# Products of decays with keys and queries moved from GpSimd to VectorE in a hybrid attention step on eight cores

## The chip, the cores and the metric

The kernel runs on the 8 cores of one Trainium2 chip; every core executes the same program on its own share of the inputs. The metric is the device time of the slowest core in microseconds (us). Engines are named as in the profile: PE is TensorE (PEld its weight loads), DVE is VectorE, ACT is ScalarE, POOL is GpSimd, SP is SyncE, which issues most transfers.

## The reference, cut to what matters

One layer of a streaming encoder is computed for a prompt of 2048 frames and for 32 new frames of a running stream: an input projection, eight heads of forgetting attention (FoX), four heads of gated linear attention (GLA), an output projection and a SwiGLU. The change concerns the products inside GLA. For a chunk of tokens, with `g` the log decays of each key channel:

```python
b = jnp.cumsum(g, axis=1)
o_inter = jnp.einsum('blhk,bhkv->blhv', qf * jnp.exp(b), S)
diff = b[:, :, None] - b[:, None, :]
decay = jnp.exp(jnp.where(tri, diff, -jnp.inf))
A = jnp.einsum('bthk,bshk,btshk->bhts', qf, kf, decay)
o_intra = jnp.einsum('bhts,bshv->bthv', A, vf)
k_dec = kf * jnp.exp(b_last[:, None] - b)
S_new = jnp.exp(b_last)[..., None] * S + jnp.einsum('blhk,blhv->bhkv', k_dec, vf)
```

The decay between two tokens of a chunk is split by levels (halves of 64, 32, 16 and 8 tokens, and a diagonal part within 8 tokens), so that each level's part of `A` is a matmul of decayed queries with decayed keys. "Decayed keys" are exponentials times keys; for the diagonal part they are multiplied by the query as well.

## The kernel before, in words

The program has three stages, each with its own buffers, and a barrier of all engines between them: `project` (input projection), `attend` (both kinds of attention) and `merge_and_ffn` (output projection and SwiGLU). The change is in `attend`.

`attend` is one software pipeline of 59 steps, written out by hand: each engine runs `for step in range(NSTEP)` and at each step does what tables of step numbers give it. FoX has 48 slots of scores (8 heads of 6 chunks of 512 keys), one per step:

- PE `score(n)` makes the scores of slot n at step n; two banks of PSUM hold them, so it waits until DVE has taken slot n-2.
- DVE `peak(n)` (L1227) copies them to SBUF with their maximum, in the same step.
- ACT `exp(e)` runs four steps later, PE `turn(m)` (L1508, transposes) seven steps later, ACT `take_turned(m)` (L1109) copies the transposes, and PE `times_v` (L1522) is one step behind that. `turn(m)` waits for the copy of slot m-1.
- At the steps that leave 2 when divided by 6, from step 14 on, a head ends: DVE takes its output (`take`, L1240), inverts the sums and scales it (`norm`, L1256), which waits for PE's `rows_of` (L1532). At steps 2, 8, 14 and so on DVE also makes the low part of the next head's queries (`low_q`, L1214).

GLA goes along in the same steps. Tokens are handled in 9 groups: group 0 is the 32 new frames, groups 1 to 8 are 256 prompt tokens each. Groups 0 and 1 are prepared ahead of the loop. For group g of 2 to 8, `PREP_AT` puts three parts at steps 6g-9, 6g-7 and 6g-5, which leave 3, 5 and 1 when divided by 6:

- DVE `arguments(g, part)` writes the arguments of the exponentials to `ex` (L1276 to L1305). They stand behind `peak` in the step.
- ACT `exps(g, part)` takes them through Exp into `kx` (L1119, 128 partitions of 1024 elements: two levels), behind that step's `exp` and `take_turned`.
- POOL `decayed(g, part)` multiplies `kx` by the keys in place (L1066, 128x1024); after part 2 it multiplies the diagonal level, 128x512, by the queries (L1070). It tells `kx_step` and `kx_ready`.
- DVE `queries(g)` (L1322) makes the decayed queries one step of preparation later.

`kx_ready` of group g is waited for by PE's `scores` of its two chunks at steps 6g+3 and 6g+6, and by SP's `load_gates(g + 2)`, which loads `kr` and `bs` for the group after next. `kx` has three buffers, `kr` and `bs` two.

The cached rows of the 32 new frames fill the first steps: at odd steps up to 15 DVE runs a scan of 512 elements (`sum_suffix`, L1358), at even steps 2 to 18 it adds scores and takes maxima (`bias`, L1369 and L1375). Every third step from step 6 is a tick: DVE `weigh` (L1332, L1336) at its start, and `update` (L1348) in the step after it.

Ahead of the loop POOL fills memory with constants; the last of these, `qx[:, 2]`, stands behind the products of groups 0 and 1. DVE does, in this order: `arguments(0)`, `arguments(1, 0)` and `(1, 1)`, `queries(0)`, `low_q(0)`, the output gate (L1409, L1412), `arguments(1, 2)`, `low_q(1)`, `queries(1)`.

Of the kernel before, what the change touches and what calls it, by code (L numbers as in the profile page):

```python
# [19 lines left out]
ALU = mybir.AluOpType  # L20
# [3 lines left out]
NCORES = 8  # L24
P = 128
# [23 lines left out]
OP = SEQ // NCORES  # L49
# [33 lines left out]
def fill_identity(pool, ident, filled, value):  # L83

    pool.memset(ident[:], 0.0).then_inc(filled, 1)
    pool.wait_ge(filled, value + 1)
    pool.affine_select(out=ident[:], in_=ident[:], compare_op=ALU.not_equal, fill=1.0, base=0,
                       pattern=[[-1, P]], channel_multiplier=1).then_inc(filled, 1)
# [647 lines left out]
L_DIAG, L_END, NEX = NLV, NLV + 1, NLV + 2  # L736
# [3 lines left out]
GRP = 256  # L740
# [3 lines left out]
GBUF = 3  # L744
PARTS = 3
KINDS = [slice(0, 2), slice(2, 4), slice(4, NEX)]
# [11 lines left out]
def tick_at(t):  # L758
    return TICK0 + 3 * t
# [3 lines left out]
PREP_AT = {tick_at(2 * g - 5) + 2 * i: (g, i) for g in range(2, NGROUP) for i in range(PARTS)}  # L763
# [8 lines left out]
NSTEP = tick_at(NCHUNK) + 2  # L772
# [9 lines left out]
def attend(nc, d):  # L782
    with ExitStack() as ctx:
# [43 lines left out]
        q = sb("q_l", [P, 2, OWN])  # L827
        kr = sb("kr", [P, 2, 2, GRP])
# [5 lines left out]
        kx = sb("kx", [P, GBUF, NEX, 2, GRP])  # L834
# [34 lines left out]
        zeroed, c_in = sem("zeroed"), sem("cl_in")  # L869
        g_in, gv_in = [sem("gl_in0"), sem("gl_in1")], [sem("gv_in0"), sem("gv_in1")]  # L870
        st_in, r_in = sem("st_in"), sem("r_in")
        pick_done, args, diag_arg, args_set, k_exp, q_exp = (
            sem("pick_done"), sem("args"), sem("diag_arg"), sem("args_set"), sem("k_exp"), sem("q_exp"))
        kx_step, q_ready, kx_ready = sem("kx_step"), sem("q_ready"), sem("kx_ready")
# [8 lines left out]
        def tokens(g):  # L883

            return (GRP * (g - 1), GRP) if g else (SEQ, NEW)
# [9 lines left out]
        def last_chunk(g):  # L895
            return GCH * g
# [19 lines left out]
        def eighths(ap):  # L916
            return ap.rearrange("p g (m e) -> p g m e", e=NCORES)
# [122 lines left out]
        @block.gpsimd  # L1040
        def _(pool):
            fill_identity(pool, ident, filled, 0)
            pool.wait_ge(filled, 2)
            pool.tensor_copy(ident16[:], ident[:]).then_inc(filled, 1)
            pool.memset(ones[:], 1.0).then_inc(filled, 1)
            pool.tensor_tensor(fold[:], ident[:, 0:P // 2], ident[:, P // 2:P], ALU.add).then_inc(fold_set, 1)
            pool.memset(sel[:], 0.0).then_inc(filled, 1)
            pool.memset(qblk[:], 0.0).then_inc(filled, 1)
            pool.wait_ge(filled, 6)
            pool.memset(sel[0:GK, 0], 1.0).then_inc(filled, 1)  # L1050
            pool.wait_ge(filled, 7)
            pool.memset(sel[GK:P, 1], 1.0).then_inc(filled, 1)
            pool.wait_ge(filled, 8)
            pool.memset(qx[:, 0], 0.0).then_inc(filled, 1)
            pool.memset(qx[:, 1], 0.0).then_inc(filled, 1)
            pool.memset(eps[:], EPS).then_inc(filled, 1)
            pool.memset(st[:, 1], 0.0).then_inc(filled, 1)
            pool.memset(s[:], 0.0).then_inc(filled, 1)

            def decayed(g, part):  # L1060

                b, kbuf, (tok, n) = g % 2, g % GBUF, tokens(g)
                m, q0 = n // NCORES, (OP if g == 0 else (GRP // NCORES) * (g - 1))
                pool.wait_ge(k_exp, PARTS * g + part + 1)
                x = kx[:, kbuf, KINDS[part], :, 0:n]
                pool.tensor_tensor(x, x, kr[:, b:b + 1, :, 0:n].to_broadcast([P, 2, 2, n]), ALU.mult).then_inc(kx_step, 1)  # L1066
                if part == PARTS - 1:
                    pool.wait_ge(kx_step, PARTS * (g + 1))
                    x = eighths(kx[:, kbuf, L_DIAG, :, 0:n])
                    pool.tensor_tensor(x, x, q[:, :, q0:q0 + m].unsqueeze(3).to_broadcast([P, 2, m, NCORES]), ALU.mult).then_inc(kx_ready, 1)  # L1070

            pool.wait_ge(c_in, 48)
            for g in range(2):
                for part in range(PARTS):
                    decayed(g, part)
            pool.memset(qx[:, 2], 0.0).then_inc(filled, 1)
            for step in range(NSTEP):
                if step in PREP_AT:
                    decayed(*PREP_AT[step])

        @block.scalar
        def _(act):
# [127 lines left out]
        def _(dve):  # L1210
            def low_q(h):
                b = h % 2
                dve.wait_ge(q_hi, h + 1)
                dve.tensor_tensor(qb[0:HD, b], qraw[0:HD, b], qa[0:HD, b].bitcast(F32), ALU.subtract).then_inc(q_lo, 1)  # L1214
# [44 lines left out]
            def arguments(g, part):  # L1259
# [28 lines left out]
                else:  # L1288
# [15 lines left out]
                    dve.wait_ge(diag_arg, g + 1)  # L1304
                    dve.tensor_scalar(ex[:, L_DIAG, :, 0:n], ex[:, L_DIAG, :, 0:n], 0.0, None, ALU.min).then_inc(args_set, 1)  # L1305

            def queries(g):
                kbuf, (tok, n) = g % GBUF, tokens(g)
                m, q0 = n // NCORES, (OP if g == 0 else (GRP // NCORES) * (g - 1))
                dve.wait_ge(q_exp, g + 1)  # L1310
                if g == 2:
                    dve.wait_ge(filled, 14)
                if g >= GBUF:
                    c = last_chunk(g - GBUF) + 1
                    dve.wait_ge(l_done, c)
                    dve.wait_ge(out_done, c)
                w = min(m, CQ)
                for e in range(2):
                    half = slice(e * GK, (e + 1) * GK)
                    for cc in range(m // w):  # L1320
                        own = slice(cc * w, (cc + 1) * w)
                        last = dve.tensor_tensor(qx[half, kbuf, :, :, cc, e, 0:w],  # L1322
                                                 q[half, :, q0 + cc * w:q0 + (cc + 1) * w].unsqueeze(1).to_broadcast([GK, NQX, 2, w]),
                                                 eq[half, :, :, own], ALU.mult)
                last.then_inc(q_ready, 1)
# [78 lines left out]
            dve.wait_ge(filled, 13)  # L1404
            dve.memset(s[:, 0:1], 0.0).then_inc(suffix, 1)
            queries(0)
            low_q(0)
            dve.wait_ge(sig, 1)
            dve.tensor_scalar(gn[:], gn[:], GK ** -0.5, None, ALU.mult).then_inc(gate, 1)  # L1409
# [4 lines left out]
            arguments(1, 2)  # L1414
            low_q(1)
            queries(1)
            for step in range(NSTEP):
                n, e, m, v, h, i = fox_at(step)
                if i == 0 and h is not None:
# [9 lines left out]
                    norm(h)  # L1429
                if step % NFC == 2 and 2 <= step // NFC + 1 < HEADS:  # L1430
                    low_q(step // NFC + 1)
                if step in PREP_AT:
                    arguments(*PREP_AT[step])
                if step in QUERIES_AT:
                    queries(QUERIES_AT[step])
# [17 lines left out]
                if SVALUE_AT.get(step - 3) == NCC:  # L1453
                    dve.wait_ge(so_turned, 1)
                    for e in range(2):
                        rows = slice(e * HD, (e + 1) * HD)
                        x = ps[rows, B_SA, P:2 * P].rearrange("p (k r) -> p k r", k=HEADS // 2)[:, :, e * ON:(e + 1) * ON]
# [624 lines left out]
```

## Time and profile before

| | us |
|---|---|
| median of 3 runs | 1060.13 |
| lowest and highest run | 1056.35, 1062.33 |
| the profiled execution | 1055.69 |
| its span on the slowest core (core 4) | 1054.1 |
| spans of the other cores | 1038.6 to 1053.6 |
| PE busy over the span | 852.3 |
| DVE busy | 485.7 |
| ACT busy | 367.1 |
| POOL busy | 245.2 |

The profile covers one execution; all rows below are of core 4. Its page gives busy times over the whole span, which mixes three stages with different limits: from about 505 to 775 us the core is in `attend`. A line number is that of the kernel before. In a timeline a row gives the start, the duration, the engine and the instruction, and in brackets how long the engine stood idle ahead of it and who ended that.

### The profile page before, as it was taken

What the parts mean: (1) busy time and instruction counts of PE and PEld (TensorE: products, weight loads), DVE (VectorE), ACT (ScalarE), POOL (GpSimd) and SP (SyncE); (2) the same over time, 40 slices, a digit from 0 to 9 for tenths busy, and PEclk for the clock granted to TensorE, in tenths of its full rate; (3) what the DMA queues carried; (4) which work ended last, traced back from release to release, by engine and by line L of the source; (5) the groups of instructions that cost most, each with busy time, mean ns of one, the idle gap of its engine ahead of it and who ended that gap; (6) DMA issues with size and microseconds to landing.
All of it is one profiled execution on the core that took longest, in us unless ns stands there. A gap on an engine that the chain in (4) does not pass through costs nothing. (4 is left out here: it accounts for less than half of the span.)

```text
span 1054.1 us, 16311 instructions; the slowest of 8 cores (1038.6 to 1054.1 us)
## 1 busy us (share of the span) xinstructions
PE 852.3 (81%) x5563; PEld 689.0 (65%) x5563; DVE 485.7 (46%) x815; ACT 367.1 (35%) x643; POOL 245.2 (23%) x118
## 2 busy tenths in 40 slices
PE   0699999899999999980248868877764799999995
PEld 0597687678767867870014445554544699999994
DVE  2841363561454137101748745456323367777322
ACT  2432221430341134111115455454533354445331
POOL 2460011110030012012413322222003234444430
PEclk9999999999999999995559888898886999999998
DMA  8203134311422362419897654790018435556611
GB/s 277 93 6 121 47 120 150 92 60 51 160 71 72 123 167 85 147 43 199 164 282 199 202 118 109 214 226 21 29 32 282 158 104 181 186 180 228 192 53 41
DMA packets 62031, 139.29 MB, mean 132 GB/s; under 512 B 11872, under 2 KB 30576, under 8 KB 57040
## 3 DMA queue, kind: packets, MB, share of 16 engines
q1 hardware_dynamic: 59488, 127.59, 41.4%
q10 hardware_dynamic: 2464, 10.66, 3.1%
q8 instruction: 47, 0.77, 0.3%
q14 instruction: 32, 0.26, 0.1%
HBM read 108.88 MB, written 29.35 MB: 131 GB/s over the span
## 5 line engine op out<-in xcount | busy, mean ns | idle before, releaser
L1938 PE MATMUL ps_ffn<-h,wsp_n 128*128 128x260 f32 x1056 | 130.3, 287 | 4.3 <-DVE h L1885 4.2
L1938 PEld LDWEIGHTS ps_ffn<-h,wsp_n 128*128 128x128 f32 x1056 | 129.8, 191 | 5.4 <-issue 5.2
L1764 POOL TENSOR_TENSOR wsp_n<-wraw_n,wsp_n 128x1024 fp32r<-128x1024 f32 (+1 forms) x34 | 90.8, 2672 | 141.9 <-ACT wsp_n L1806 141.9
L697 PE MATMUL ps_project<-h_high,w_high 128*128 128x512 f32 (+2 forms) x320 | 118.6, 371 | 2.0 <-POOL h_low L385 2.0
L697 PE MATMUL ps_project<-h_high,w_low 128*128 128x512 f32 (+2 forms) x320 | 117.1, 366 | 0.0
L697 PE MATMUL ps_project<-h_low,w_high 128*128 128x512 f32 (+2 forms) x320 | 116.7, 365 | 0.0
L385 POOL TENSOR_TENSOR h_low<-x_raw,h_high 128x2048 fp32r<-128x2048 f32 (+2 forms) x10 | 42.5, 4249 | 296.1 <-ACT h_high L425 296.1
L697 PE MATMUL ps_project<-w_high,h_high 128*128 128x512 f32 (+1 forms) x272 | 107.2, 394 | 0.0
L697 PE MATMUL ps_project<-w_low,h_high 128*128 128x512 f32 (+1 forms) x272 | 106.2, 390 | 0.0
L697 PE MATMUL ps_project<-w_high,h_low 128*128 128x512 f32 (+1 forms) x272 | 106.1, 390 | 0.0
L1066 POOL TENSOR_TENSOR kx<-kx,kr 128x1024 f32<-128x1024 f32 (+1 forms) x27 | 59.7, 2214 | 188.4 <-ACT kx L1119 188.4
L1806 ACT ACTIVATE wsp_n<-wraw_n 128x1024 fp32r<-128x1024 f32 (+1 forms) x68 | 76.9, 1133 | 53.0 <-PE ps_ffn L1938 52.8
L1490 PE MATMUL ps_attend<-ka,qa 128*128 128x512 f32 x48 | 26.3, 549 | 60.8 <-DVE qb L1214 36.3
L697 PEld LDWEIGHTS ps_project<-h_high,w_high 128*128 128x128 f32 x320 | 68.1, 213 | 10.6 <-issue 2.3
L697 PEld LDWEIGHTS ps_project<-h_low,w_high 128*128 128x128 f32 x320 | 68.2, 213 | 7.9
L697 PEld LDWEIGHTS ps_project<-h_high,w_low 128*128 128x128 f32 x320 | 68.1, 213 | 8.0
L1764 DVE TENSOR_TENSOR wsp_n<-wraw_n,wsp_n 128x1024 fp32r<-128x1024 f32 (+1 forms) x34 | 45.7, 1347 | 56.3 <-ACT wsp_n L1806 56.3
L1938 PE MATMUL ps_ffn<-a,wsp_n 128*128 128x260 f32 x528 | 65.7, 285 | 0.0
L1938 PEld LDWEIGHTS ps_ffn<-a,wsp_n 128*128 128x128 f32 x528 | 64.3, 189 | 0.4
L697 PEld LDWEIGHTS ps_project<-w_high,h_high 128*128 128x128 f32 (+1 forms) x272 | 49.8, 183 | 17.8 <-issue 6.1
L541 DVE TENSOR_REDUCE ssum<-x_square 128x256 f32<-128x2048 f32 (+2 forms) x10 | 34.4, 3443 | 57.4 <-ACT x_square L414 57.4
L1867 DVE TENSOR_TENSOR a<-act_in,a 128x260 fp32r<-128x260 f32 x22 | 50.7, 2306 | 17.7 <-ACT a L1840 17.1
(203 smaller groups left out, 1356.5 us busy)
## 6 DMA issues: line engine op xcount, KB each, us to landing
w_raw<-in_w_in SPq DMA_DIRECT2D x24, 512.0 KB, 13.0
wraw_n<-in_w_gate SPq DMA_DIRECT2D x22, 512.0 KB, 3.3
wraw_n<-in_w_up SPq DMA_DIRECT2D x22, 512.0 KB, 4.4
wraw_n<-in_w_down SPq DMA_DIRECT2D x16, 704.0 KB, 5.1
x_raw<-in_x_all ACTq DMA_DIRECT2D x8, 1024.0 KB, 8.9
cache<-in_cache_k SPq DMA_DIRECT2D x8, 1024.0 KB, 12.9
cache<-in_cache_v SPq DMA_DIRECT2D x8, 1024.0 KB, 8.0
out_new_kT<-stage SPq DMA_DIRECT2D x16, 256.0 KB, 3.0
```

The lines of the kernel that those rows point to most:

```text
L385: pool.tensor_tensor(xs_view(i, h_ring[LO]), xs_view(i, x_raw), xs_view(i, h_high).bitcast(F32), ALU.subtract).then_inc(h_lo, 1)
L541: dve.tensor_reduce(ssum[:, i % 2, 0:n], xs_view(i, x_square).rearrange("p k t -> p t k"), AX.X, ALU.add).then_inc(summed, 1)
L697: last = pe.matmul(out, lhs, rhs, start=k == 0 and m == 0, stop=k == KD - 1 and m == 2)
L1066: pool.tensor_tensor(x, x, kr[:, b:b + 1, :, 0:n].to_broadcast([P, 2, 2, n]), ALU.mult).then_inc(kx_step, 1)
L1490: pe.matmul(out, qa[:, b, rows], ka[:, b, cols], start=True, stop=False)
L1764: return e.tensor_tensor(wsp[:, t % SPLIT, LO, 0:k], wraw[:, t % RAW, 0:k], wsp[:, t % SPLIT, HI, 0:k].bitcast(F32), ALU.subtract)
L1806: act.activation(wsp[:, t % SPLIT, HI, 0:k], wraw[:, t % RAW, 0:k], ACT.Copy).then_inc(w_hi, 1)
L1867: dve.tensor_tensor(a2[:, LO, n], act_in[:, n % 2], a2[:, HI, n].bitcast(F32), ALU.subtract).then_inc(a_lo, 1)
L1938: last = pe.matmul(bank(t), wsp[:, t % SPLIT, w, k], rhs, start=i == 0 and k == 0 and m == 0, stop=(kind != "down" or i == 1) and k == dep ...
```

## The change

`decayed` becomes a function of DVE, with the same instructions, waits and semaphores. POOL keeps its fills, and the one of `qx[:, 2]` now waits for nothing. Ahead of the loop DVE makes the products of group 0 behind `queries(0)` and those of group 1 behind `queries(1)`. In the loop each part's products come one step behind its exponentials, at steps that leave 4, 0 and 2 when divided by 6: behind `peak`, `update`, `norm` and `low_q`, ahead of `bias` and of the next step's work.

```diff
@@ block.gpsimd
             pool.memset(s[:], 0.0).then_inc(filled, 1)
 
-            def decayed(g, part):
-
-                b, kbuf, (tok, n) = g % 2, g % GBUF, tokens(g)
-                m, q0 = n // NCORES, (OP if g == 0 else (GRP // NCORES) * (g - 1))
-                pool.wait_ge(k_exp, PARTS * g + part + 1)
-                x = kx[:, kbuf, KINDS[part], :, 0:n]
-                pool.tensor_tensor(x, x, kr[:, b:b + 1, :, 0:n].to_broadcast([P, 2, 2, n]), ALU.mult).then_inc(kx_step, 1)
-                if part == PARTS - 1:
-                    pool.wait_ge(kx_step, PARTS * (g + 1))
-                    x = eighths(kx[:, kbuf, L_DIAG, :, 0:n])
-                    pool.tensor_tensor(x, x, q[:, :, q0:q0 + m].unsqueeze(3).to_broadcast([P, 2, m, NCORES]), ALU.mult).then_inc(kx_ready, 1)
-
-            pool.wait_ge(c_in, 48)
-            for g in range(2):
-                for part in range(PARTS):
-                    decayed(g, part)
             pool.memset(qx[:, 2], 0.0).then_inc(filled, 1)
-            for step in range(NSTEP):
-                if step in PREP_AT:
-                    decayed(*PREP_AT[step])
@@ block.vector
+            def decayed(g, part):
+
+                b, kbuf, (tok, n) = g % 2, g % GBUF, tokens(g)
+                m, q0 = n // NCORES, (OP if g == 0 else (GRP // NCORES) * (g - 1))
+                dve.wait_ge(k_exp, PARTS * g + part + 1)
+                x = kx[:, kbuf, KINDS[part], :, 0:n]
+                dve.tensor_tensor(x, x, kr[:, b:b + 1, :, 0:n].to_broadcast([P, 2, 2, n]), ALU.mult).then_inc(kx_step, 1)
+                if part == PARTS - 1:
+                    dve.wait_ge(kx_step, PARTS * (g + 1))
+                    x = eighths(kx[:, kbuf, L_DIAG, :, 0:n])
+                    dve.tensor_tensor(x, x, q[:, :, q0:q0 + m].unsqueeze(3).to_broadcast([P, 2, m, NCORES]), ALU.mult).then_inc(kx_ready, 1)
...
             queries(0)
+            for part in range(PARTS):
+                decayed(0, part)
             low_q(0)
...
             queries(1)
+            for part in range(PARTS):
+                decayed(1, part)
             for step in range(NSTEP):
...
                 if step % NFC == 2 and 2 <= step // NFC + 1 < HEADS:
                     low_q(step // NFC + 1)
+                if step - 1 in PREP_AT:
+                    decayed(*PREP_AT[step - 1])
                 if step in PREP_AT:
                     arguments(*PREP_AT[step])
```

On DVE, the piece of steps 10 and 11 reads as follows before the change: `peak`, `update`, `bias`, and then the next step's `peak` and `arguments(3, 1)`.

```order
L1227 TENSOR_SCALAR pexp,tops<-ps_attend 128x512
L1348 SCALAR_TENSOR_TENSOR st<-st,eend,ps_attend 128x128 x2
L1369 TENSOR_TENSOR s<-ps_attend,s 128x512
L1375 TENSOR_REDUCE stops<-s 128x1
L1227 TENSOR_SCALAR pexp,tops<-ps_attend 128x512
L1234 TENSOR_REDUCE ntop<-tops 128x1
L1276 TENSOR_TENSOR ex<-bs 128x16x16
L1276 TENSOR_TENSOR ex<-bs 128x32x8
```

And with the change (line numbers are those of the changed kernel):

```order
L1208 TENSOR_SCALAR pexp,tops<-ps_attend 128x512
L1341 SCALAR_TENSOR_TENSOR st<-st,eend,ps_attend 128x128 x2
L1294 TENSOR_TENSOR kx<-kx,kr 128x1024
L1362 TENSOR_TENSOR s<-ps_attend,s 128x512
L1368 TENSOR_REDUCE stops<-s 128x1
L1208 TENSOR_SCALAR pexp,tops<-ps_attend 128x512
L1215 TENSOR_REDUCE ntop<-tops 128x1
L1257 TENSOR_TENSOR ex<-bs 128x16x16
L1257 TENSOR_TENSOR ex<-bs 128x32x8
```

The product of part 0 has come between `update` and `bias`, and the next `peak` and the next arguments stand behind it.

At step 8 DVE ran `peak`, `low_q`, `bias`, and then step 9 with `weigh` and `peak`:

```order
L1227 TENSOR_SCALAR pexp,tops<-ps_attend 128x512
L1214 TENSOR_TENSOR qb<-qraw,qa 64x256
L1369 TENSOR_TENSOR s<-ps_attend,s 128x512
L1375 TENSOR_REDUCE stops<-s 128x1
L1332 TENSOR_TENSOR ps_attend<-ps_attend,mask 128x384
```

With the change:

```order
L1208 TENSOR_SCALAR pexp,tops<-ps_attend 128x512
L1195 TENSOR_TENSOR qb<-qraw,qa 64x256
L1294 TENSOR_TENSOR kx<-kx,kr 128x1024
L1298 TENSOR_TENSOR kx<-kx,q_l 128x512
L1362 TENSOR_TENSOR s<-ps_attend,s 128x512
L1368 TENSOR_REDUCE stops<-s 128x1
L1325 TENSOR_TENSOR ps_attend<-ps_attend,mask 128x384
```

Both products of part 2 now stand between `low_q` and `bias`. The order on PE, ACT and SP is the same in both kernels.

## Rows read from the trace of the kernel before

**Rows 1.** The page: the span and the busy time of each engine.
```profile
span 1054.1 us, 16311 instructions; the slowest of 8 cores (1038.6 to 1054.1 us)
PE 852.3 (81%) x5563; PEld 689.0 (65%) x5563; DVE 485.7 (46%) x815; ACT 367.1 (35%) x643; POOL 245.2 (23%) x118
```

**Rows 2.** The chain that ended last, at the start of the stage behind `attend`.
```profile
792.25 8.28 DMA wraw_n<-in_w_out
```

**Rows 3.** Busy time by stretch: PE, PEld, DVE, ACT, POOL, granted clock, DMA share, GB/s.
```profile
480.00:540.00 60.00, 11.68 (x54) 4.38 (x54) 22.90 (x51) 8.69 (x15) 11.63 (x10) 0.53 0.96 207
...
541.00:594.00 53.00, 39.48 (x266) 20.48 (x266) 40.65 (x98) 23.43 (x58) 17.05 (x8) 0.74 0.81 224
```

**Rows 4.** Groups of POOL from 500 to 770 us: busy us, mean ns, idle, releaser.
```profile
L1066 POOL TENSOR_TENSOR kx<-kx,kr 128x1024 f32<-128x1024 f32 x24 | 58.0, 2418 | 168.6 <-ACT kx L1119 168.6
L1070 POOL TENSOR_TENSOR kx<-kx,q_l 128x512 f32<-128x512 f32 x8 | 8.6, 1074 | 1.1
```

**Rows 5.** Two lines of DVE: duration in ns, smallest, median, largest; forms.
```profile
L1764 DVE TENSOR_TENSOR wsp_n<-wraw_n,wsp_n x34: 1209/1213/2190, 808.0 to 1025.5; 128x1024 fp32r<-128x1024 f32 x26, 128x1408 fp32r<-128x1408 f32 x8
L1290 DVE TENSOR_TENSOR ex<-bown,bs x9: 219/684/691, 498.9 to 732.8; 128x512 f32<-128x512 f32 x8, 128x64 f32<-128x64 f32 x1
```

**Rows 6.** Timeline ahead of the loop and up to step 3: POOL, DVE and SP's queue.
```profile
504.89 4.67 POOL L1066 TENSOR_TENSOR kx<-kx,kr 128x1024 f32<-128x1024 f32 x2 [1.93 <-ACT kx L1119]
504.96 2.32 DVE L1409 TENSOR_SCALAR gn<-gn 128x4 f32<-128x4 f32 x1
507.38 3.67 DVE L1412 SCALAR_TENSOR_TENSOR gr<-gr,gn,pexp 128x260 f32<-128x260 f32 x4
515.13 1.89 DVE L1214 TENSOR_TENSOR qb<-qraw,qa 64x256 fp32r<-64x256 f32 x1 [2.02 <-ACT qa L1094]
...
523.15 7.24 SPq L970 DMA_DIRECT2D cache<-in_cache_k  x1
...
530.96 0.47 SPq L954 DMA_DIRECT2D bs<-scratch_gsum  x1
...
542.01 0.76 DVE L1276 TENSOR_TENSOR ex<-bs 128x256 f32<-128x256 f32 x2 [12.42 <-DMA bs<-scratch_gsum]
```

**Rows 7.** Timeline of DVE, step 10 and the start of step 11.
```profile
568.95 0.67 DVE L1227 TENSOR_SCALAR_CACHE_REDUCE pexp<-ps_attend 128x512 f32<-128x512 f32 x1
...
569.53 0.60 DVE L1348 SCALAR_TENSOR_TENSOR st<-st,eend,ps_attend 128x128 f32<-128x128 f32 x2
...
570.84 0.69 DVE L1375 TENSOR_REDUCE stops<-s 128x1 f32<-128x512 f32 x1
571.45 0.68 DVE L1227 TENSOR_SCALAR_CACHE_REDUCE pexp<-ps_attend 128x512 f32<-128x512 f32 x1
```

**Rows 8.** Timeline of ACT and PE behind step 11.
```profile
573.20 1.06 ACT L1119 ACTIVATE kx<-ex 128x1024 f32<-128x1024 f32 x1 [2.00 <-DVE ex L1276]
...
576.03 0.66 PE L1508 MATMUL ps_attend<-ident_f,pexp 128*128 128x128 f32 x4
```

**Rows 9.** Timeline of DVE, from `low_q` of step 8 to `weigh` of step 9.
```profile
560.70 0.72 DVE L1214 TENSOR_TENSOR qb<-qraw,qa 64x256 fp32r<-64x256 f32 x1 [1.42 <-ACT qa L1094]
...
562.12 0.69 DVE L1375 TENSOR_REDUCE stops<-s 128x1 f32<-128x512 f32 x1
562.72 0.56 DVE L1332 TENSOR_TENSOR ps_attend<-ps_attend,mask 128x384 f32<-128x384 f32 x1
```

**Rows 10.** Timeline of DVE: waits behind the places of steps 12, 20, 22 and 38.
```profile
579.21 0.69 DVE L1227 TENSOR_SCALAR_CACHE_REDUCE pexp<-ps_attend 128x512 f32<-128x512 f32 x1 [1.50 <-PE ps_attend L1493]
...
623.73 0.57 DVE L1332 TENSOR_TENSOR ps_attend<-ps_attend,mask 128x384 f32<-128x384 f32 x1 [2.36 <-PE ps_attend L1552]
...
632.60 0.69 DVE L1227 TENSOR_SCALAR_CACHE_REDUCE pexp<-ps_attend 128x512 f32<-128x512 f32 x1 [2.26 <-PE ps_attend L1493]
...
714.40 0.57 DVE L1332 TENSOR_TENSOR ps_attend<-ps_attend,mask 128x384 f32<-128x384 f32 x1 [0.84 <-PE ps_attend L1552]
```

**Rows 11.** Timeline of PE: one score matmul at 1.2 GHz, one at 2.4 GHz.
```profile
546.10 0.77 PE L1490 MATMUL ps_attend<-ka,qa 128*128 128x512 f32 x1 [13.11 <-DVE pexp L1227]
...
573.30 0.48 PE L1490 MATMUL ps_attend<-ka,qa 128*128 128x512 f32 x1
```

## The prediction, made before the changed kernel ran

> **What bounds the kernel now.** I read the page first [rows 1]: PE is busy for 81% of the span, DVE for 46%, POOL for 23%. That is a mean over three stages and settles nothing, because the change touches `attend` alone. Next I read the chain that ended last. It goes back only to the stage behind `attend`, which begins with a load of w_out [rows 2] that nothing issues before `attend` is over. So every microsecond that `attend` gains or loses is passed on whole, and the question is what sets the pace inside it.
>
> The stretches say that two things do [rows 3]. From 480 to 540 us transfers do: their share is 0.96, PE works for 11.7 of 60 us. From 541 to 594 us (steps 4 to 14) DVE is the busiest engine, 40.7 of 53 us, PE has 39.5. I then went through DVE's timeline step by step. A full step takes 4 to 5 us and works as a ring over two steps: PE's scores, DVE's `peak` and `arguments`, ACT's exponentials and its copy of the transposes, PE's next transposes, the next scores. Two rows show DVE as a link that others wait for: ACT stood idle for 2.0 us until DVE's arguments of step 11 were there, and PE's transposes that need ACT's next copy start at 576.03 [rows 8]. POOL is no link of this ring: its 24 large products wait for ACT each time [rows 4] and no engine waits for them; a group's products end some 8 steps ahead of PE's first use of them.
>
> **The change, part by part.** I number the places by step. "Left over" is how long DVE waits, behind the new product, for something that the product doesn't delay.
>
> *What leaves POOL*: 58.0 us in 24 products of 128x1024 and 8.6 us in 8 of 128x512 [rows 4]. Nobody waited for them, so by itself this gives nothing.
>
> *What comes to DVE*: no row shows this operation there, so I bound it. Its nearest row is a TENSOR_TENSOR of 128x1024 on DVE, 1.21 us at the median and up to 2.19 us in a mixed group [rows 5]; the 128x512 form takes 0.68 us [rows 5]. From below, half of the larger (0.6 us) would need a faster mode, which the 0.68 us for half the elements speaks against; from above, POOL's own 2.42 us [rows 4]. I take 1.21 us and 0.68 us. Instructions that follow each other overlap by about 0.08 us (L1375 starts at 570.84, lasts 0.69, and the next starts at 571.45 [rows 7]), so a product displaces its followers by 1.13 us. Part 2 has both, and the second waits for the first to be written: 1.13 + 0.1 + 0.65 = 1.9 us. In the loop that makes 7 groups x (1.13 + 1.13 + 1.9) = 29 us more on DVE. What of it counts depends on the place.
>
> *Ahead of the loop* (groups 0 and 1). Group 0's products are a few short ones, about 1.0 us; group 1's are 3 x 1.13 + 0.75 = 4.1 us. Against it stands a relief: while POOL multiplies, some DVE instructions take far longer than their like. The gate's scaling of 128x4 takes 2.32 us beside POOL's two products of 4.67 us, the four of 128x260 take 3.67 us, `low_q` takes 1.89 us [rows 6] against 0.72 us in step 8 [rows 9]. Taking 0.2 us, 1.7 us (four of 0.48, overlapped) and 0.4 us as undisturbed, and 0.9 us for `queries(1)`, the relief is about 2.1 + 2.0 + 1.5 + 0.9 = 6.5 us. The sum ahead of the loop is 5.1 - 6.5 = -1.4 us, and I cost it at nothing: at step 3 DVE waits 12.42 us for `bs`, a transfer that SP could issue only at 530.96, behind a cache load whose issue took 7.24 us in a full queue [rows 6], 25 us after group 0's products let it. If that cover were gone, the -1.4 us would count.
>
> *First place of a group* (part 0, steps 4, 10, 16, 22, 28, 34, 40). In step 10 DVE runs from `peak` to the next `peak` at 571.45 without a pause [rows 7], and steps 4 and 16 look the same: there scans and `bias` fill DVE. Nothing is left over, and the arguments of the next step, which ACT waits for, are late by 1.13 us. PE's transposes behind them would come later by somewhat less, since PE was itself busy until just before 576.03 [rows 8]: I take 0.3 us off in steps 10 and 16. 1.13 + 0.8 + 0.8 = 2.7 us. From step 22 on the scans are over and DVE waits for the next scores, 2.26 us in step 22 [rows 10], as it does at the three places that follow: nothing.
>
> *Second place* (part 1, steps 6, 12, 18, ..., 42). DVE waits for scores at all seven, shortest in step 12: 1.50 us [rows 10] against 1.13. Nothing. With `bias` behind it, it is a close fit, not a free one.
>
> *Third place* (part 2, 1.9 us). In step 8 no head ends; behind `low_q` DVE goes on without a pause into `weigh` at 562.72 [rows 9]: 1.9 us. In step 20 `weigh` waits 2.36 us for PE [rows 10], and steps 14, 26, 32 and 44 leave over about 2 us or more: nothing. In step 38 `weigh` waits only 0.84 us [rows 10]: 1.9 - 0.84 = 1.1 us. The norm, which PE waits for, is ahead of the product and isn't delayed.
>
> *Semaphores and queues.* `kx_ready` comes 1 to 2 us later in a third place. Behind it SP's queue holds the next gates, needed more than 20 us later, and PE's scores follow 7 steps later. DVE's new wait for `k_exp` is met when it comes to it, since it comes one step later. `qx[:, 2]` is filled earlier, which nobody waits for.
>
> Sum: 2.7 + 1.9 + 1.1 = 5.7 us, and I round to 5.9 for waits that fit closely. Against the profiled execution that gives 1055.7 + 5.9 = 1061.6 us. That execution lies 4.4 us below the median of the three runs, 1060.13 us, so for the median I forecast **1066.0 us**. A change of 0.5%, 5.3 us, is about what a measurement of this kernel can tell from none, so the forecast stands just beyond that edge.
>
> **The rivals.**
>
> *It is hidden nearly whole.* What speaks for it: PE has 39.5 us of work against DVE's 40.7 us from 541 to 594 us [rows 3]. If PE's queue and not DVE's arguments paces steps 4 to 16, then DVE's unbroken run in step 10 is only an engine that keeps up, and it can be 1 us late. Against it stands ACT's wait of 2.0 us for DVE [rows 8]. It decides if PE's transposes start on time in step 12. Then of the 5.7 us only step 8 can count in part: +1, 1061 us. This is the case on the other side: not slower by what can be told.
>
> *The relief counts.* Rows show DVE held up beside POOL [rows 6]. If the start of `attend` isn't set by the transfer, its -1.4 us counts, and in the loop `low_q` of step 8 with 0.72 us [rows 9] is perhaps 0.3 us too long, three such make -0.9 us. Then 5.9 - 2.3 = +3.6, 1063.7 us. What makes DVE wait beside POOL is stated in the Trainium skill, SBUF — State Buffer, section Who interferes with whom: a VectorE instruction with two inputs in SBUF, or in a two-port mode, shares an interface with a GpSimd instruction that reads SBUF, and whichever comes second waits until the other is done. By that rule every such meeting would go, and the change would gain by it. In the loop, though, DVE's work beside POOL mostly reads PSUM, and a `peak` beside it takes the same 0.67 to 0.69 us.
>
> *The clock falls more often.* A score matmul takes 0.77 us at 1.2 GHz and 0.48 us at 2.4 GHz [rows 11], and in 541 to 594 us the granted clock is 0.74 [rows 3]. PE was idle for 13.1 us ahead of the slow one. At each head's end PE waits and the clock falls for a while already. If DVE's longer steps lengthen the pauses, one more step per head at 1.2 GHz costs about 0.3 us for each of up to three score matmuls, 0.8 us, for 7 heads +5.6: 1071.6 us.
>
> *DVE's product costs more than its like*, 2.42 us as on POOL [rows 4]: each of the 21 places takes 1.2 us more, and the second places no longer fit. About +25 us, 1085 us. The 0.68 us of a broadcast operand at L1290 [rows 5] speaks against it.
>
> **How the numbers follow.** The forecast has 0.50, with its own range 1062 to 1070; hidden 0.19; relief 0.11; clock 0.13; the dear product 0.02; faster than before by over 0.5%, by something that I haven't named, 0.05. The range of 1060 to 1073 leaves out the last two and the edges of the others, in all 2 in 10. Slower by over 0.5% holds when the time is above 1065.4: about 0.38 of the forecast's 0.50, the clock's 0.13 and 0.02, with a little of the relief's: 0.54. Within 0.5%: 0.12 + 0.19 + 0.10, or 0.41. Faster 0.05.
>
> **What the new profile would show.** Right: L1294 (the product, on DVE) at 1.2 us; steps 5, 11, 17 and 9 start later against step 4 by the terms above, and the second places start nothing later; the `bs` wait at step 3 still there and longer by what DVE gained ahead of it; `low_q` and the gate short again. Wrong: a DVE product above 1.5 us, a time from `peak` of step 3 to that of step 47 that grows by less than 3 or more than 9 us, a wait of DVE for `k_exp`, or a stage start that moved with DVE.

## The result, and the profile after

The changed kernel takes 1065.51 us at the median of six runs (1064.98 to 1066.67), the kernel before 1061.43 us in six runs beside it. The ratio is 1.0048, with an interval of [1.0027, 1.0068]: 5.1 us slower by the ratio and 4.1 us by the medians, where 5.9 were forecast. The median is 0.5 us below the 1066.0 us of the forecast. The change is a touch inside the edge of 0.5% (5.3 us): the prediction gave 0.54 to a time beyond that edge and 0.41 to one within it. Below, the medians are of all executions of a kernel, a few of which ran 3 to 7% slower with a lower clock on part of the chip; the ratios, and the differences taken from them, leave those out. The profiled execution of the changed kernel took 1066.3 us. The page of that execution, beside [rows 1]:

```profile
span 1064.7 us, 16310 instructions; the slowest of 8 cores (1045.3 to 1064.7 us)
PE 859.7 (81%) x5563; PEld 691.9 (65%) x5563; DVE 511.5 (48%) x851; ACT 367.1 (34%) x643; POOL 176.0 (17%) x82
```

36 instructions went from POOL to DVE. POOL lost 69 us and DVE gained only 26, though the products take it about 36 by the rows below: its other instructions became shorter by about 10 (this page is of core 7 and that of [rows 1] of core 4). All other rows of the changed kernel here, where no other core is named, are of core 4, the core of the rows before. Two lines of DVE, as durations in ns (smallest, median, largest) and forms:

```profile
L1294 DVE TENSOR_TENSOR kx<-kx,kr x27: 282/1218/1226, 505.4 to 746.7; 128x1024 f32<-128x1024 f32 x24, 128x128 f32<-128x128 f32 x3
L1298 DVE TENSOR_TENSOR kx<-kx,q_l x9: 225/692/693, 506.2 to 748.0; 128x512 f32<-128x512 f32 x8, 128x64 f32<-128x64 f32 x1
```

The product costs 1.22 us (forecast 1.21) and 0.69 us (forecast 0.68), half of POOL's 2.42 us [rows 4], and the duration of the large form hardly varies. Now the first place of step 10, in DVE's timeline, against [rows 7]:

```profile
571.68 0.67 DVE L1208 TENSOR_SCALAR_CACHE_REDUCE pexp<-ps_attend 128x512 f32<-128x512 f32 x1
...
572.27 0.60 DVE L1341 SCALAR_TENSOR_TENSOR st<-st,eend,ps_attend 128x128 f32<-128x128 f32 x2
572.79 1.22 DVE L1294 TENSOR_TENSOR kx<-kx,kr 128x1024 f32<-128x1024 f32 x1
573.92 0.68 DVE L1362 TENSOR_TENSOR s<-ps_attend,s 128x512 f32<-128x512 f32 x1
575.06 0.69 DVE L1368 TENSOR_REDUCE stops<-s 128x1 f32<-128x512 f32 x1 [0.46 <-DVE s L1362]
575.66 0.68 DVE L1208 TENSOR_SCALAR_CACHE_REDUCE pexp<-ps_attend 128x512 f32<-128x512 f32 x1
```

The product begins at 572.79 and its follower at 573.92: 1.13 us displaced, as forecast. Before, this step took 2.50 us from `peak` to `peak`; now it takes 3.98 us, 1.48 more. So 0.35 us came on top, and the row of `stops` shows where: it starts 1.14 us after `s`, not the usual 0.79, and names only DVE itself as what it waited for. The last section comes back to this.

Behind it, on ACT and PE, against [rows 8]:

```profile
577.41 1.06 ACT L1100 ACTIVATE kx<-ex 128x1024 f32<-128x1024 f32 x1 [3.48 <-DVE ex L1257]
...
580.07 0.63 PE L1507 MATMUL ps_attend<-ident_f,pexp 128*128 128x128 f32 x4 [1.23 <-ACT pt L1090]
```

ACT's wait for the arguments was 2.00 us and is 3.48 us: the whole delay arrived there. And PE, whose transposes had followed its own earlier work directly, now idles 1.23 us ahead of them. The third place, step 8, against [rows 9]:

```profile
561.80 0.42 DVE L1195 TENSOR_TENSOR qb<-qraw,qa 64x256 fp32r<-64x256 f32 x1 [1.42 <-ACT qa L1075]
562.14 1.21 DVE L1294 TENSOR_TENSOR kx<-kx,kr 128x1024 f32<-128x1024 f32 x1
563.45 0.69 DVE L1298 TENSOR_TENSOR kx<-kx,q_l 128x512 f32<-128x512 f32 x1
...
564.85 0.69 DVE L1368 TENSOR_REDUCE stops<-s 128x1 f32<-128x512 f32 x1
565.45 0.56 DVE L1325 TENSOR_TENSOR ps_attend<-ps_attend,mask 128x384 f32<-128x384 f32 x1
```

From the start of `low_q` to that of `weigh` it is 3.65 us, before it was 2.02: 1.63 more. The two products displace 1.92 us, but `low_q` is 0.42 us instead of 0.72 now that POOL is silent. And the start, against [rows 6]:

```profile
506.63 0.15 DVE L1404 TENSOR_SCALAR gn<-gn 128x4 f32<-128x4 f32 x1
506.89 1.69 DVE L1407 SCALAR_TENSOR_TENSOR gr<-gr,gn,pexp 128x260 f32<-128x260 f32 x4
512.66 0.42 DVE L1195 TENSOR_TENSOR qb<-qraw,qa 64x256 fp32r<-64x256 f32 x1 [2.01 <-ACT qa L1075]
...
523.32 1.28 DVE L1351 TENSOR_TENSOR_SCAN s<-ones_l,s 128x512 f32<-128x512 f32 x1 [3.39 <-DMA s<-in_cache_f]
...
541.98 0.76 DVE L1257 TENSOR_TENSOR ex<-bs 128x256 f32<-128x256 f32 x2 [12.25 <-DMA bs<-scratch_gsum]
```

The scaling of the gate fell from 2.32 to 0.15 us, the four of 128x260 from 3.67 to 1.69, `low_q` from 1.89 to 0.42, and the wait for `bs` ends at the same 542 us as before. But that wait didn't grow: 12.25 us, 12.42 before. What DVE gained was taken up earlier, in step 1, by the first scan, which waits for the cached decays. Its row in the kernel before:

```profile
523.24 1.29 DVE L1358 TENSOR_TENSOR_SCAN s<-ones_l,s 128x512 f32<-128x512 f32 x1 [2.69 <-DMA s<-in_cache_f]
```

From the start of `queries(0)` to the first `peak` it is 14.8 us before and 13.4 us after on every core. The scan's wait grew from 2.7 to 4.8 us at the median of the cores; that for `bs` went from 11.3 to 11.0 us.

The stretch from 541 to 594 us, with the columns of [rows 3]:

```profile
541.00:594.00 53.00, 36.33 (x237) 18.21 (x238) 44.98 (x99) 22.06 (x54) 0.00 (x0) 0.76 0.77 207
```

DVE works 45.0 us of it instead of 40.7, and PE gets less done.

Lastly the steps. I took the time from one `peak` to the next in both traces, on each core, and the median over the cores of the difference, in us. All other steps from 4 to 46 are within 0.2 us:

| step | forecast | measured | what stands there |
|---|---|---|---|
| 4 | +1.13 | +1.13 | first place |
| 8 | +1.9 | +1.63 | third place |
| 10 | +0.8 | +1.49 | first place |
| 16 | +0.8 | +1.14 | first place |
| 18 | 0 | +0.80 | second place; clock |
| 38 | +1.1 | +0.50 | third place |
| 40, 41, 45 | 0 | +0.75, +0.46, −1.8 | head's end, clock |
| 17, 19, 23, 24, 30 | 0 | −0.23, −0.35, +0.35, −0.36, +0.37 | |
| 14, 20, 32, 36, 42 | 0 | −0.25, +0.32, −0.25, +0.25, −0.29 | scatter between cores |

The first four are the same on all eight cores to 0.1 us. Step 18 isn't: four cores are longer by 0.22 to 0.27 us and four by 1.34 to 1.47 us. From its `peak` to the next, core 4 before, then cores 4 and 7 of the changed kernel (columns as in [rows 3]):

```profile
603.90:608.53 4.63, 4.02 (x54) 2.76 (x52) 2.29 (x8) 2.69 (x11) 2.29 (x1) 1.00 1.06 227
...
608.29:613.16 4.87, 3.22 (x39) 2.17 (x39) 2.47 (x8) 2.91 (x11) 0.00 (x0) 1.00 1.02 212
...
609.68:615.74 6.06, 4.41 (x36) 2.73 (x37) 2.47 (x8) 3.49 (x12) 0.00 (x0) 0.75 1.02 212
```

DVE works 2.47 us of the step on both cores; the granted clock is 1.00 on one and 0.75 on the other. The step medians from 4 to 46 sum to +5.4 us; the whole way from `peak` 4 to `peak` 47 is longer by 2.6 to 11.0 us by core, 6.5 at the median.

### The profile page after: what moved, and what is told of

It is laid out like the page before. It is cut to its first block and busy times, and to the rows that moved or that the text cites. A ratio compares the mean times of both kernels' runs of the same rounds, so it can differ in the third digit from the quotient of the medians.

```text
span 1064.7 us, 16310 instructions; the slowest of 8 cores (1045.3 to 1064.7 us)
## 1 busy us (share of the span) xinstructions
PE 859.7 (81%) x5563; PEld 691.9 (65%) x5563; DVE 511.5 (48%) x851; ACT 367.1 (34%) x643; POOL 176.0 (17%) x82
## 5 line engine op out<-in xcount | busy, mean ns | idle before, releaser
L1521 PE MATMUL ps_attend<-pt,va 128*64 128x256 f32 (+15 forms) x256 | 48.3, 326 | 14.9 <-DVE ot L1221 14.9
```

The lines of the kernel that those rows point to most:

```text
L1521: last = pe.matmul(ps[0:HD, B_FO, first:OP], va[:, (h // 2) % 2, key, (h % 2) * HD:(h % 2 + 1) * HD], pt[:, m % 2, base + first:base + OP] ...
```

## The experiments

Four theories were on the table. **A**: the time is lost only where DVE runs on without a pause, at the products of steps 4, 8, 10 and 16; the other 17 places of the loop are free but for some 0.5 us at step 38. **B**: DVE is simply the busier engine, and each product costs an even share wherever it stands. **C**: the clock of TensorE does it, by longer pauses. **D**, on the start: the relief beside POOL is worth time once the transfers don't hide it.

To move single products, the product became one function for either engine, with a list of the places that stay on GpSimd; where the engine changes, it waits for the products before. All edits are against the changed kernel:

```
+ON_POOL = [(2, 0), (2, 2), (3, 0), (4, 0)]
...
+        def decayed(e, g, part):
...
+            e.wait_ge(k_exp, PARTS * g + part + 1)
+            before = PARTS * g + part
+            if before and (divmod(before - 1, PARTS) in ON_POOL) != ((g, part) in ON_POOL):
+                e.wait_ge(kx_step, before)
+                e.wait_ge(kx_ready, g)
...
+            for step in range(NSTEP):
+                if step in PREP_AT and PREP_AT[step] in ON_POOL:
+                    decayed(pool, *PREP_AT[step])
...
-                if step - 1 in PREP_AT:
-                    decayed(*PREP_AT[step - 1])
+                if step - 1 in PREP_AT and PREP_AT[step - 1] not in ON_POOL:
+                    decayed(dve, *PREP_AT[step - 1])
```

**The four packed products back on GpSimd.** The edit is the one above, `ON_POOL` with (group, part) of steps 4, 8, 10 and 16.

> The changed kernel, but the products of the four places where DVE had no pause (part 0 of groups 2, 3 and 4 at steps 4, 10 and 16, part 2 of group 2 at step 8) stay on POOL; the other 17 places of the loop and the start are on DVE. Theory A (the loss is made at the packed places alone): steps 4, 8, 10 and 16 last as before the change, and the kernel is within 1 us of the kernel before; only step 38 keeps some 0.5 us. Theory B (every product on DVE costs an even share of the 5 us, wherever it stands): 17 of 21 places remain, about +4 us against before. Theory C (the loss is the lower granted clock): the loss follows the time at 1.2 GHz, not the places; about +2 to +5 us as with the change.

Measured: 1058.13 us, 1.0011 [0.9997, 1.0025] of the kernel before (1055.87 us on this chip). Steps 4, 10 and 16 have their old length and 8 is 0.13 us longer; 18 has its old length on all eight cores, and 11 has 0.37 us more. Steps 38 (+0.51), 40 (+1.12), 41 (+0.54) and 45 (−1.6) keep what they had in the changed kernel. The way from step 4 to 47 is longer by 0.1 us at the median. Four of 21 products carry nearly all of the loss; the 1.1 us (0.11%) that the others and the start leave are within the interval.

**Only the four on VectorE**, the mirror of it: `ON_POOL` is every other place.

> The mirror image: only those four places are on DVE, all else (start and 17 places) stays on POOL. Theory A: steps 4, 8, 10 and 16 last longer by 1.1, 1.6 to 1.9, 1.1 to 1.5 and 1.1 us, in all about +5 us against before, nearly the whole loss of the change. Theory B: 4 of 21 shares, +1 us. Theory C: somewhere from 0 to +5 us, following the clock.

Measured: 1062.29 us, 1.0053 [1.0034, 1.0073]. Steps 4, 8, 10 and 16 are longer by 1.13, 1.63, 1.14 and 1.14 us, as in the changed kernel but for the 0.35 us of step 10. Step 18, whose own product is on GpSimd here, is longer again: by 0.2 us on five cores, and by 1.2 to 1.6 us on three with a granted clock of 0.73 to 0.78 in it. DVE's timeline of step 10 in this kernel:

```profile
568.60 0.60 DVE L1354 SCALAR_TENSOR_TENSOR st<-st,eend,ps_attend 128x128 f32<-128x128 f32 x2
569.12 1.22 DVE L940 TENSOR_TENSOR kx<-kx,kr 128x1024 f32<-128x1024 f32 x1
570.25 0.69 DVE L1375 TENSOR_TENSOR s<-ps_attend,s 128x512 f32<-128x512 f32 x1
571.04 0.69 DVE L1381 TENSOR_REDUCE stops<-s 128x1 f32<-128x512 f32 x1
```

`stops` follows `s` by 0.79 us here, without a wait, though the product is the same. The two kernels differ by 4.4 us by their ratios, on one chip, where the steps say 5.0.

**A second instruction of the same size, at free places.** At steps 24, 30, 36 and 42 (second places) VectorE also reads the 128x1024 of arguments once more into a spare corner that nothing uses:

```
+DOUBLED = [(5, 1), (6, 1), (7, 1), (8, 1)]
...
+        again = sb("again", [P, 2, 2])
...
+            if (g, part) in DOUBLED:
+                e.tensor_reduce(again[:], ex[:, KINDS[part], :, 0:n], AX.X, ALU.max)
```

> The changed kernel with one more DVE instruction of 128x1024 elements (a maximum over the exponentials' arguments into a spare corner, about 1.2 us, used by nobody) behind the product at steps 24, 30, 36 and 42, where DVE still waits 2.1 to 4.2 us for PE. DVE does 4.5 us more work. Theory A: it fits into the waits, the steps keep their length and the kernel takes the time of the changed kernel within 1 us. Theory B: some 0.24 us for each, +1 us. If DVE's busy time as such were the bound: +4.5 us.

**The same at the packed places**, with `DOUBLED = [(2, 0), (2, 2), (3, 0), (4, 0)]`:

> The changed kernel with the same additional instruction behind the products at steps 4, 8, 10 and 16. Theory A: each goes straight into the step, 4 x 1.13 = +4.5 us over the changed kernel, some +9.5 us over the kernel before. Theory B: +1 us over the changed kernel. Theory C: no relation to the place.

Measured: at the free places 1063.37 us, 1.0066 [1.0049, 1.0083]; at the packed ones 1068.81 us, 1.0115 [1.0096, 1.0133]. In the first no step is longer than in the changed kernel by over 0.15 us at the median. Its ratio is 1.9 us above that of the changed kernel, which ran on another chip, and the two intervals overlap; so that it is within 1 us is seen in the steps and not in the times. In the second, steps 4, 8 and 16 are 1.13 or 1.14 us longer still. Step 10, of that kernel:

```profile
571.53 1.22 DVE L942 TENSOR_TENSOR kx<-kx,kr 128x1024 f32<-128x1024 f32 x1
572.66 1.21 DVE L948 TENSOR_REDUCE again<-ex 128x4 f32<-128x1024 f32 x1
573.79 0.68 DVE L1379 TENSOR_TENSOR s<-ps_attend,s 128x512 f32<-128x512 f32 x1
574.57 0.69 DVE L1385 TENSOR_REDUCE stops<-s 128x1 f32<-128x512 f32 x1
```

It grew by only 0.77 against the changed kernel, since the pause of 0.35 us ahead of `stops` is gone again. The same four instructions cost 5.4 us more at one set of places than at the other, on the same chip. B would have had them alike, and falls. Of the 5.4 us the steps themselves show 4.2; against the kernel before, the doubled packed places came out at 12.1 us where I had said 9.5. That surplus stays open.

**The start on VectorE alone.** `ON_POOL` is the 21 places of the loop, so only the products of groups 0 and 1 are on VectorE.

> The kernel before, with the products of groups 0 and 1 alone moved to DVE (ahead of the loop); all products of the loop stay on POOL. Theory A: the gate's 128x4 takes about 0.2 us instead of 2.3 and low_q 0.4 instead of 1.9, DVE's first peak shifts by some 1 us, and none of it counts, because step 3 still waits for the transfer of bs: DVE's next row at the same moment as before within the scatter of the cores, the loop as before, the kernel within 1 us of the kernel before. Rival (the relief beside POOL counts): 1.4 us or more faster.

Measured: 1057.85 us, 1.0008 [0.9991, 1.0025]. A gain of 1.4 us would have been 0.9987 and is outside the interval. The gate takes 0.15 us and `low_q` 0.42, as in the changed kernel, and the first `peak` comes 1.35 us sooner after `queries(0)`. The wait for the cached decays took what was gained, 4.3 us at the median for 2.7; that for `bs` is as long as before (11.0 us at the median for 11.3). On core 7, the core of its page:

```profile
540.54 0.76 DVE L1282 TENSOR_TENSOR ex<-bs 128x256 f32<-128x256 f32 x2 [11.87 <-DMA bs<-scratch_gsum]
```

**The wait for `bs` taken away.** All products on GpSimd as before, but SP issues the loads of group 2's gates (`bs` is one of them) ahead of the first loads of the cache, not behind a third:

```
+            load_gates(2)
             for i in range(2):
                 load_cache(i)
...
-                if step in GATES_AT:
+                if step in GATES_AT and GATES_AT[step] > 2:
                     load_gates(GATES_AT[step])
```

> All products on POOL as before; SP issues the loads of kr and bs for group 2 ahead of the first two cache loads instead of behind the third. Theory A says that step 3 waits 12 us for this transfer, so the wait becomes shorter and the whole time falls by 3 to 9 us, the rest taken back by the cache loads that come later. Rival (the queues are full anyhow, any order moves the same bytes before step 4): within 1 us of the kernel before.

Measured: 1047.74 us, 0.9918 [0.9885, 0.995], faster than either kernel. `peak` of step 4 comes at 531.7 us, 9.2 earlier, by the medians of the cores. Only four fast executions stand behind it, from 1045.53 to 1053.65 us, hence the wide interval. What PE waits for at the start is next the cache's load, in its timeline:

```profile
526.61 1.94 PE L1628 MATMUL ps_attend<-cache,qblk 128*32 128x512 f32 x8 [4.96 <-DMA cache<-in_cache_k]
...
539.09 1.94 PE L1628 MATMUL ps_attend<-cache,qblk 128*32 128x512 f32 x8 [3.33 <-DMA cache<-in_cache_k]
```

and DVE no longer waits at all for `bs`:

```profile
530.67 0.76 DVE L1283 TENSOR_TENSOR ex<-bs 128x256 f32<-128x256 f32 x2
```

**The changed kernel with the same early load**, and **the four packed products on GpSimd with it**:

> The changed kernel with the same early load. The steps of the loop last as in the changed kernel (1.1, 1.6, 1.5 and 1.1 us longer at steps 4, 8, 10 and 16). If with the early load DVE's work ahead of the loop sets the start, its net relief of 1.4 us counts, and this is 3.6 us slower than the same early load with products on POOL; if transfers still set it, about 5 us slower.

> The early load together with the four products of steps 4, 8, 10 and 16 on POOL and all others on DVE. Theory A: the steps of the loop as in the kernel before, the start as with the early load: 3 to 9 us faster than the kernel before, within 1 us of the early load with all products on POOL, perhaps 1 us better if DVE's relief ahead of the loop counts now.

Measured: 1055.64 us (0.9985 [0.997, 1.0001]) and 1052.39 us (0.996 [0.994, 0.998]). Both are dearer against the kernel with early gates than I had said: by their ratios +7.1 us, where I had said 5 or 3.6, and +4.4, where I had said within 1. In the first, steps 4, 8, 10 and 16 are longer than in that kernel by 1.13, 1.45, 1.49 and 1.14 us at the median; 5.2 of 7.1 us are these. In the second, steps 4 and 16 are not longer, step 8 is by 0.2 and step 10 by 0.6 us at the median, with scatter between the cores. I took three more kernels on another chip to see which half it was: the early load again, with the start on VectorE, and with the 17 free places on VectorE.

> The kernel of e6 again (all products on POOL, early load of kr and bs for group 2), for a comparison on one chip with the next two: again 0.8% below the kernel before, between 0.5% and 1.1%.

> The kernel of e9 with the products of groups 0 and 1 alone on DVE. It asks which half of e8's 4.7 us over e6 comes from the start. Theory A (transfers set the start: step 2 and step 6 wait for cache loads): within 1 us of e9. Rival D (DVE reaching the loop earlier, or POOL being idle, moves when PE's clock rises or how the loads interleave, and the start costs something by itself): 2 us or more over e9.

> The kernel of e9 with only the 17 places of the loop that have a pause on DVE; the start and steps 4, 8, 10 and 16 stay on POOL. Theory A: +0.5 us at step 38, otherwise nothing, so within 1.5 us of e9. Rival B' (the free places aren't free in sum, 0.2 us each, by pushing PE's pauses and with them its clock): +3 to +4 us.

Measured, against 1055.69 us of the kernel before on this chip:

| kernel | us | ratio |
|---|---|---|
| early gates, products on GpSimd | 1049.48 | 0.9942 [0.9927, 0.9957] |
| early gates, and the start on VectorE | 1048.18 | 0.9939 [0.9924, 0.9954] |
| early gates, and the 17 free places on VectorE, without the start | 1049.75 | 0.9951 [0.9938, 0.9965] |

By the ratios the start gives 0.3 us and the 17 places cost 0.9 us; each ratio is only known to 1.6 us, so neither can be told from nothing. In the traces the loop of the kernel with the 17 places, from `peak` 4 to `peak` 47, is as long as without them at the median of the cores.

D isn't shown, and isn't refuted either. With the wait for `bs` gone the relief gives nothing that can be told, but 1.35 us would hardly be told here, and the first scan still waits for the cached decays, 4.6 us at the median with the start on VectorE and 2.4 without. So this experiment took away the second cover and left the one that had worked.

The surplus of 4.4 us isn't clear of the noise. The repeated kernel with early gates stands 0.24% (2.5 us) higher against the kernel before than its first sample, and against the repeated one the surplus is 1.9 us. In the traces the same kernel's loop is 1.5 us longer in its second profile than in its first. What is left stays open.

## Why the prediction was right

**What bounds the kernel.** Right: on core 4 the loop is 5.8 us longer and the load of w_out that opens the next stage starts 5.2 us later, and the loop's end moved with a few of DVE's instructions. The experiments that put four products back, moved them alone and doubled them show it directly.

**The price of the product.** Right to 1%: 1.22 and 0.69 us, 1.13 us displaced. The dear product is out.

**The start at nothing.** The price was right, and is shown with only the start moved (1.0008). The net gain of DVE was right too, 1.35 us for 1.4. The cover was named wrongly: the prediction had the wait for `bs` take the gain and said that it would grow. It didn't; the wait for the cached decays, two steps earlier, took it. What the Trainium skill says in SBUF — State Buffer, section Who interferes with whom, the trace bears out for the instructions themselves: those of DVE with two inputs in SBUF are freed when POOL is silent (3.67 to 1.69 us, 1.89 to 0.42), and `peak`, which reads PSUM, is 0.67 us with and without. It gave about 7 us of DVE's time ahead of the loop, of which the products took back all but 1.35. In the loop the same relief counted in step 8 (0.3 us) and in step 38 (0.2 us).

**First places.** Steps 4, 10 and 16: 1.13, 1.14 + 0.35 and 1.14 us. A term that I mis-sized is the 0.3 us that I took off for PE in steps 10 and 16: PE did become idle (1.23 us ahead of the transposes) but the next scores still came by the full amount later: the wait of the following `peak`, 1.50 us in [rows 10], shrank to 0.40, by just the product of step 12, and by nothing for a cover. I had read a busy PE as a cover, and its work there was itself part of what moved. From step 22 on the product itself costs nothing, as forecast; step 40's 0.75 us is one of the clock, below.

**Second places.** Right for the product: all seven fit. In step 12 the wait of 1.50 us [rows 10] shrank to 0.40. But the sum had nothing for step 18, which measured +0.80 us at the median. Its own product isn't the cause: with that product on VectorE and the four packed ones on GpSimd the step keeps its length on all eight cores, and with the four alone on VectorE it grows. It is a second cost of the four, and the prediction had no term for it.

**Third places.** Step 8 measured 1.63 for 1.9, by the 0.3 us of `low_q` that I had put into a rival and not into the sum. Step 38 measured 0.50 for 1.1: the wait for `weigh` went, but it wasn't all. DVE's timeline of before, then of the changed kernel:

```profile
711.54 0.62 DVE L1214 TENSOR_TENSOR qb<-qraw,qa 64x256 fp32r<-64x256 f32 x1
712.09 1.48 DVE L1452 TENSOR_SCALAR s<-ps_attend,srinv 8x128 f32<-8x128 f32 x4
...
715.92 0.69 DVE L1227 TENSOR_SCALAR_CACHE_REDUCE pexp<-ps_attend 128x512 f32<-128x512 f32 x1 [0.23 <-PE ps_attend L1491]
```


```profile
717.06 0.41 DVE L1195 TENSOR_TENSOR qb<-qraw,qa 64x256 fp32r<-64x256 f32 x1
717.39 1.21 DVE L1294 TENSOR_TENSOR kx<-kx,kr 128x1024 f32<-128x1024 f32 x1
718.70 0.69 DVE L1298 TENSOR_TENSOR kx<-kx,q_l 128x512 f32<-128x512 f32 x1
719.31 1.48 DVE L1451 TENSOR_SCALAR s<-ps_attend,srinv 8x128 f32<-8x128 f32 x4
720.82 0.57 DVE L1325 TENSOR_TENSOR ps_attend<-ps_attend,mask 128x384 f32<-128x384 f32 x1
...
722.04 0.68 DVE L1208 TENSOR_SCALAR_CACHE_REDUCE pexp<-ps_attend 128x512 f32<-128x512 f32 x1
```

From `low_q` to `weigh` it was 2.86 us [rows 10] and is 3.76: 0.90 more, less than the forecast by the 0.21 us that `low_q` got shorter. And the next `peak`, 1.52 us behind `weigh` before, is 1.22 us behind it now, so that 0.60 are left on this core: the wait of `peak` for PE, 0.23 us, was a second cover that I had not looked for.

**Sum.** Forecast 5.7: the same five terms measured 1.13 + 1.63 + 1.49 + 1.14 + 0.50 = 5.9. The misses cancelled: +0.35 of step 10 wasn't forecast by anything, +0.3 twice was taken off wrongly, and 0.9 was too much at steps 8 and 38. That the sum fits to 0.2 us is in part luck, and so is the median: the five terms leave out step 18, the loop as a whole grew by 6.5 us at the median of the cores, and the times by 4.1 to 5.1 us.

**The clock.** Not a cost at each head, but it isn't nothing, and it goes with the four packed products. In step 18 the clock fell to 0.73 to 0.78 on some cores of every kernel that has the four on VectorE, 17 of 40 cores in five kernels, and the step then takes 5.8 to 6.3 us, not 4.9. In the eight kernels without them, the one before among them, it is 1.00 on all 64 cores. In the changed kernel the four cores where it fell are those whose loop grew by 6.6 to 11.0 us; on the other four it grew by 2.6 to 6.4. The chip's time is that of its slowest core, so about 1.1 us of the loss may be this, an estimate from the two groups of cores in step 18; no run takes the one without the other, and why the clock falls there wasn't tried. At the heads' ends around steps 40 to 45 the low stretch mostly moved. Windows of before, then of the changed kernel, for steps 40 and 41 and for 45 (columns as in [rows 3]):

```profile
719.90:726.50 6.60, 5.19 (x47) 3.30 (x46) 4.14 (x13) 4.32 (x13) 2.38 (x2) 1.00 0.35 84
743.60:750.80 7.20, 5.25 (x39) 3.17 (x38) 1.70 (x7) 5.55 (x17) 0.00 (x0) 0.76 0.03 3
```

```profile
725.90:734.20 8.30, 6.29 (x44) 4.00 (x44) 5.26 (x14) 4.96 (x14) 0.00 (x0) 0.79 0.24 66
751.20:756.50 5.30, 4.24 (x39) 2.55 (x38) 1.72 (x6) 5.04 (x16) 0.00 (x0) 0.93 0.06 12
```

The clock was whole in the first window and low in the second; now it is 0.79 and 0.93. Steps 40 and 41 lose 1.2 us, step 45 gains 1.8. These changes come with the free places and not with the four: step 40 is longer in the first experiment and unchanged in the second. As C was stated, the whole loss by the clock and no relation to the place, it fell.

## What to carry to other kernels

In this kernel, moving work to an engine that is 46% busy cost its length where that engine runs without a pause and others wait for its next result, and at most about 1 us in all at the 17 other places; so list the places and look at each, before and after the end of the pause. Here four of 21 places carried the loss, and the relief that DVE got from a silent GpSimd, though real, lay under a transfer. Ask which wait comes first behind the gain: it is the first one that takes it, and taking away a later one tests nothing. And look at the cores one by one: a clock that falls on half of them adds to the slowest. The order of loads in SP's queue was worth more than the choice of engine: two loads of 256 KB that DVE needs soon, put ahead of those of 1 MB, gave 0.6 to 0.8%.

## What the hardware showed that I had not expected

DVE pauses for about 0.35 us at one or two places of its own instruction stream in the loop, in the same step on all eight cores, with no other engine named. In the kernel before it lies in step 19:

```profile
610.00 0.60 DVE L1348 SCALAR_TENSOR_TENSOR st<-st,eend,ps_attend 128x128 f32<-128x128 f32 x2 [0.44 <-issue]
```

In the changed kernel it lies in steps 10 and 23, in the first two experiments in step 11, and with the doubled packed places in none. (Steps 24 and 30 changed by as much, but DVE shows no pause of its own in them.) It moves when instructions are added ahead of it, so it seems to hang on their count or place and not on what they compute: counted from the first record of DVE in the trace, waits included, the two pauses of the changed kernel are 256 records apart, and that of the first two experiments is within one record of its first. Its cause wasn't tried. It makes an added instruction look dearer or cheaper by 0.35 us in a single step.

SP's issue of a load can take 7 to 8 us when others are ahead of it: in the kernel with early gates, on core 4, the issues of `va` and of the next cache loads took 8.47 and 7.97 us, and a cache load of the kernel before shows 7.24 us [rows 6]. Its size alone doesn't set this: the first two cache loads, each of the same 1 MB, were issued in 0.94 us together in that kernel with early gates, a few us earlier.
